# A hybrid attention and pooling layer on eight cores: forget-gate rows in two buffers issued by GpSimd, with a new order of events

## What was changed

The 512 KB row of head n is loaded straight into one of two score buffers, `e_sb[n % 2]`, and VectorE's `shift` reads and writes it in place; `cb` is gone, so the memory taken is the same. GpSimd issues these loads instead of SyncE. Row n waits for the `turn` of head n-2 instead of the `shift` of head n-1, and `shift` no longer waits for the `turn` of head n-1. Besides, `ORDER` is replaced by another order of the same events, which all engines follow; this also changes which ring slot and which PSUM bank each event gets. The list is cut here to its beginning, its first heads and its last ones.

```diff
--- before.py
+++ after.py
@@ -63,61 +63,61 @@
 ORDER = """
-xsplit0.0 l0 v0.0:0 xload0.0 s0 l1 s1 xsplit0.1 xsplit0.2 xsplit0.3 l4 s4 xload0.1 xload0.2 xload0.3 l5 s5 l2
-xload0.4 xload0.5 l3 xload0.6 s2 v0.1:0 v0.2:0 v0.3:0 xsplit0.4 xsplit0.5 s3 xsplit0.6 xsplit0.7 square0 square1
-square2 xload0.7 smalls v0.0:1 v0.1:1 v0.2:1 tload0 tload1 tload2 v0.3:1 v0.0:2 tload3 v0.0:3 v0.1:2 v0.1:3 v0.2:2
-xload1.0 v0.2:3 square3 xload1.1 xload1.2 xload1.3 v0.3:2 l8 v0.3:3 consts v0.0:4 v0.0:5 v0.1:4 tload4 k0.0:0 k0.0:1
...
-v1.3:2 v1.3:3 v1.3:4 cload0 scores0 v1.3:5 v1.3:6 v1.3:7 l25 shift0 exp0 s25 l24 s21 s20 l23 s23 l26 k1.0:1 k1.0:2
-k1.0:3 k1.0! kst1.0 u0.0:0 u0.0:1 turn0 turned0 s24 cload1 l22 s22 v1.3! u0.0:2 u0.0:3 k1.1:0 u0.0! k1.1:1 k1.1:2
-k1.1:3 k1.1! l27 s27 s26 values0 l28 s28 u0.1:0 u0.1:1 u0.1:2 u0.1:3 u0.1! collect0 unorm0 slide0.0 pool0 u1.0:0
-u1.0:1 u1.0:2 u1.0:3 scores1 l29 s29 l30 plsplit0 shift1 u1.0! l34 s34 u1.1:0 u1.1:1 u1.1:2 u1.1:3 u1.1! k2.0:0 l33
-l31 s31 s30 kst1.1 k2.0:1 k2.0:2 k2.0:3 l36 unorm1 s33 l32 s36 s32 slide1.0 u2.0:0 k2.0! u2.0:1 exp1 turn1 q1.0:0
-scores2 slide1.1 turned1 u2.0:2 u2.0:3 u2.1:0 u2.1:1 cload2 pool1 shift2 l35 s35 plsplit1 u2.1:2 u2.1:3 exp2 u2.0!
-u2.1! l37 s37 l38 l39 s38 kst2.0 unorm2 s39 q1.0:1 l40 s40 slide2.0 l41 s41 slide2.1 slide2.2 q1.0:2 l43 q1.0:3
...
-k7.0:2 k7.0:3 k7.0! k7.1:0 gated0.4 kst7.0 zt2.0! l105 s105 cload14 k7.1:1 gated4.6 k7.1:2 l103 k7.1:3 l108 turn13
-l106 l118 l111 values12 pt1.0:0 k7.1! pt1.0! kst7.1 l117 s104 collect12 s103 s106 turned13 l109 op0.0:0 l112
-scores14 shift14 late0 op0.0:1 op0.0:2 l114 s107 s111 l116 s108 l110 l121 s109 s117 op0.0:3 exp14 op0.0:4 l113
-op0.0:5 op0.0:6 s112 s110 values13 l115 collect13 turn14 cload15 s115 turned14 op0.0:7 op1.0:0 l119 s114 s113 l124
-oa0.0 scores15 shift15 s118 op1.0:1 s116 s119 l125 l120 zs3 oa0.1 l128 op1.0:2 op1.0:3 s121 exp15 s120 p_split l122
-op1.0:4 s124 values14 l126 s128 s122 l123 s123 s126 collect14 l132 s132 op1.0:5 op1.0:6 l130 zt3.0:0 zt3.0! l133
...
+xload0.0 xsplit0.0 l0 s0 xload0.1 xload0.2 l1 xsplit0.1 xsplit0.2 s1 l2 s2 l4 xsplit0.3 xsplit0.4 s4 xsplit0.5
+xload0.3 l3 s3 xload0.4 xload0.5 tload0 xsplit0.6 xsplit0.7 xload0.6 xload0.7 l5 s5 tload1 tload2 tload3 v0.0:0
+v0.1:0 v0.2:0 v0.3:0 v0.0:1 v0.1:1 v0.2:1 v0.3:1 smalls square0 xload1.0 square1 l9 square2 square3 k0.0:0 k0.0:1
+v0.0:2 v0.0:3 v0.1:2 v0.1:3 v0.2:2 v0.2:3 v0.3:2 v0.3:3 v0.0:4 v0.0:5 v0.1:4 consts k0.0:2 v0.1:5 xload1.1 k0.0:3
...
+l23 v1.3:3 qt0.0! v1.3:4 v1.3:5 s20 s23 u0.0:0 k1.0:0 k1.0:1 k1.0:2 scores0 l25 shift0 v1.3:6 v1.3:7 l24 s24 u0.0:1
+u0.0:2 u0.0:3 s25 k1.0:3 exp0 l22 v1.3! turn0 turned0 scores1 u0.0! k1.0! s22 k1.1:0 k1.1:1 l27 kst1.0 s27 cload0
+u0.1:0 u0.1:1 u0.1:2 u0.1:3 l26 s26 u0.1! k1.1:2 k1.1:3 unorm0 l28 u1.0:0 u1.0:1 u1.0:2 l33 shift1 u1.0:3 u1.1:0
+cload1 slide0.0 k1.1! l32 pool0 u1.1:1 u1.1:2 u1.1:3 plsplit0 s32 l29 l30 s28 s29 kst1.1 l34 s34 values0 s33 s30
+u1.0! l31 collect0 s31 k2.0:0 k2.0:1 k2.0:2 u1.1! k2.0:3 k2.0! unorm1 q1.0:0 l37 s37 u2.0:0 u2.0:1 slide1.0 slide1.1
+exp1 turn1 u2.0:2 u2.0:3 turned1 pool1 scores2 u2.1:0 shift2 l35 s35 l36 s36 plsplit1 kst2.0 u2.0! u2.1:1 u2.1:2
+u2.1:3 u2.1! l42 s42 exp2 l38 unorm2 scores3 slide2.0 slide2.1 slide2.2 s38 q1.0:1 q1.0:2 q1.0:3 l41 s41 l39 s39
...
+turn12 turned12 l104 s104 l107 s107 collect11 s100 k7.1:0 pt1.0:0 k7.1:1 k7.1:2 k7.1:3 exp13 pt1.0! k7.1! kst7.0
+kst7.1 values12 l102 s102 l106 l127 collect12 op0.0:0 s106 op0.0:1 l126 l105 s127 zt2.0:0 zt2.0! s126 turn13
+turned13 l112 s105 l108 s112 scores14 shift14 l109 s108 s109 l124 s124 l113 exp14 l110 gated4.6 op0.0:2 s110 op0.0:3
+l111 op0.0:4 s111 values13 l115 s115 op0.0:5 op0.0:6 op0.0:7 l114 s113 l118 s114 s118 op0.0! l116 s116 scores15
+shift15 turn14 turned14 collect13 op1.0:0 zs3 op1.0:1 l122 cload15 oa0.0 oa0.1 oa1.0 late0 l119 s119 op1.0:2 op1.0:3
+l125 l132 l121 exp15 s121 l135 s122 s135 l120 s120 oa1.1 op1.0:4 op1.0:5 s125 l130 l133 l123 values14 zt3.0:0
...
 """
@@ -349,8 +349,8 @@
         k_st = [sb("k_st0", [P, 2, S], F32R)]
         k1_region = place[0]
         k_st.append(sb("k_st1", [P, 2, S], F32R))
-        e_sb = sb("e_sb", [P, S])
-        cb = sb("cb", [P, S])
+
+        e_sb = [sb("e_sb0", [P, S]), sb("e_sb1", [P, S])]
         q_region = place[0]
         q_st = sb("q_st", [P, HEADS, 2, P], F32R)
         pt_region = place[0]
@@ -445,7 +445,7 @@
         x_in = [[sem(f"x_in{j}_{c}") for c in range(len(X_CHUNKS[j]))] for j in range(XPARTS)]
         w0_in = [sem(f"w0_in{n}") for n in range(V0_SLOTS)]
         w_in = [sem(f"w_in{j}") for j in range(RING + LATE_RING)]
-        cb_in = sem("cb_in")
+        cb_in = [sem("cb_in0"), sem("cb_in1")]
         gpost_in, xown_in = sem("gpost_in"), sem("xown_in")
         p_in = sem("p_in")
         c8_stored = sem("c8_stored")
@@ -587,13 +587,6 @@
 
                     sp.wait_ge(c8_ready, 1)
                     sp.dma_start(c8_dram, c8[:]).then_inc(c8_stored, 16)
-                elif e == ("cload", 0):
-                    sp.wait_ge(c8_stored, 16)
-                    sp.dma_start(cb[:], c8_dram[0:1, :].broadcast_to([P, S])).then_inc(cb_in, 16)
-                elif e[0] == "cload":
-                    n = e[1]
-                    sp.wait_ge(s_shifted, n)
-                    sp.dma_start(cb[:], c8_dram[n:n + 1, :].broadcast_to([P, S])).then_inc(cb_in, 16)
                 elif e == ("late", 0):
                     done(sp, LAST_X)
                     sp.dma_start(p_raw[:], p_own).then_inc(p_in, 16)
@@ -834,7 +827,7 @@
                     for q in range(2):
                         if n:
                             pe.wait_ge(t_lo, 2 * (n - 1) + q + 1)
-                        turn_blocks(tp[:, 4 * q:4 * q + 4], [e_sb[:, b * P:(b + 1) * P] for b in range(4 * q, 4 * q + 4)])\
+                        turn_blocks(tp[:, 4 * q:4 * q + 4], [e_sb[n % 2][:, b * P:(b + 1) * P] for b in range(4 * q, 4 * q + 4)])\
                             .then_inc(t_ready, 1)
                 elif e[0] == "values":
                     n = e[1]
@@ -974,7 +967,7 @@
                     n = e[1]
                     s = slice(n % 2, n % 2 + 1)
                     act.wait_ge(s_shifted, n + 1)
-                    act.activation(e_sb[:], e_sb[:], ACT.Exp, bias=neg_max[:, s], scale=-1.0, accum_out=den[:, n:n + 1])\
+                    act.activation(e_sb[n % 2][:], e_sb[n % 2][:], ACT.Exp, bias=neg_max[:, s], scale=-1.0, accum_out=den[:, n:n + 1])\
                        .then_inc(e_done, 1)
                 elif e[0] == "turned":
                     n = e[1]
@@ -1006,6 +999,17 @@
                     act.activation(mix_ssq[:, 2:3], mix_ssq[:, 2:3], ACT.Sqrt, bias=eps_sb[:], scale=1.0 / D)\
                        .then_inc(mix_rms, 1)
                     act.activation(warm[:, 1:2], eps_sb[:], ACT.Tanh)
+
+        @block.gpsimd
+        def _(pool):
+            for e in SCRIPT:
+                if e[0] == "cload":
+                    n = e[1]
+                    if n == 0:
+                        pool.wait_ge(c8_stored, 16)
+                    if n >= 2:
+                        pool.wait_ge(t_ready, 2 * (n - 1))
+                    pool.dma_start(e_sb[n % 2][:], c8_dram[n:n + 1, :].broadcast_to([P, S])).then_inc(cb_in[n % 2], 16)
 
         @block.vector
         def _(dve):
@@ -1189,11 +1193,8 @@
                     n = e[1]
                     s = slice(n % 2, n % 2 + 1)
                     dve.wait_ge(s_ready, n + 1)
-                    dve.wait_ge(cb_in, 16 * (n + 1))
-                    if n:
-                        dve.wait_ge(t_ready, 2 * n)
-
-                    dve.tensor_tensor_reduce(e_sb[:], sc[:], cb[:], -SCALE, 3e38, ALU.add, ALU.min, neg_max[:, s])\
+                    dve.wait_ge(cb_in[n % 2], 16 * (n // 2 + 1))
+                    dve.tensor_tensor_reduce(e_sb[n % 2][:], sc[:], e_sb[n % 2][:], -SCALE, 3e38, ALU.add, ALU.min, neg_max[:, s])\
                        .then_inc(s_shifted, 1)
                 elif e[0] == "zs":
                     g = e[1]
```

More of the change, by code:

```diff
@@ L65 @@
 ORDER = """
-xsplit0.0 l0 v0.0:0 xload0.0 s0 l1 s1 xsplit0.1 xsplit0.2 xsplit0.3 l4 s4 xload0.1 xload0.2 xload0.3 l5 s5 l2
-xload0.4 xload0.5 l3 xload0.6 s2 v0.1:0 v0.2:0 v0.3:0 xsplit0.4 xsplit0.5 s3 xsplit0.6 xsplit0.7 square0 square1
-square2 xload0.7 smalls v0.0:1 v0.1:1 v0.2:1 tload0 tload1 tload2 v0.3:1 v0.0:2 tload3 v0.0:3 v0.1:2 v0.1:3 v0.2:2
-xload1.0 v0.2:3 square3 xload1.1 xload1.2 xload1.3 v0.3:2 l8 v0.3:3 consts v0.0:4 v0.0:5 v0.1:4 tload4 k0.0:0 k0.0:1
-k0.0:2 k0.0:3 tload5 tload6 tload7 v0.1:5 v0.2:4 v0.2:5 v0.3:4 v0.3:5 rinv0 l12 v0.0:6 v0.0:7 v0.1:6 xsplit1.0
@@ L71 @@
[L71 to L75, removed]
@@ L76 @@
-q0.0:2 halo v1.0:3 v1.0:4 v1.0:5 f_log l17 s17 masks v1.0:6 v1.0:7 v1.0! v1.1:0 v1.1:1 q0.0:3 q0.0:4 f_turn f_sum
-q0.0:5 v1.1:2 v1.1:3 l18 s18 v1.1:4 v1.1:5 v1.1:6 v1.1:7 v1.2:0 l16 s16 k0.1! cstore q0.0:6 q0.0:7 v1.2:1 l20 kst0.0
```

(67 more changed lines are left out.)

## The program it belongs to

```python
SEQ, D_MODEL, ATTN_HEADS, HEAD_DIM, PLE_DIM = 1024, 1024, 16, 64, 256     # one layer, one batch, float32
POOL_WINDOWS = (2, 4, 8, 16)                                              # 4 groups of 256 channels

hn = rms_norm(x, norm_pre)
q, k, v, z_attn, f_logit, u_pool, z_pool = split(hn @ w_in)               # 1024 each, f_logit 16
log_f = log_sigmoid(f_logit + b_f)

# forgetting attention, per head, causal
c = cumsum(log_f, axis=1)
s = (q @ k.T) / sqrt(64) + c[query] - c[key]
attn = softmax(where(mask, s, -inf)) @ v
attn = attn * silu(z_attn)

# trailing means over 2/4/8/16 positions, minus the token, a 256x256 map per group, a scale
pool = multi_scale_pool(u_pool, w_pool, pool_scale) * silu(z_pool)

mix = concatenate([attn, pool]) @ w_out
h = x + rms_norm(mix, norm_post)
out = h + sigmoid(h @ w_pg) * (p @ w_pe)
```

## The kernel as it stood

| | us |
|---|---|
| median of the timed runs (355.82 to 356.35) | 356.08 |
| the profiled execution's own time | 355.88 |
| its span on the slowest core | 354.3 |
| spans of the eight cores | 350.3 to 354.3 |
| TensorE busy | 334.4 |
| VectorE busy | 245.8 |
| ScalarE busy | 211.9 |
| mean DMA rate over the span | 167 GB/s |

### Its profile

How to read it: one execution, slowest core, us unless ns; L and a number is a source line. 1 busy time by engine, 2 the same in 40 slices (tenths; PEclk the granted TensorE clock), 3 DMA queues, 4 the chain that set the end, 5 groups by cost and what they waited for, 6 DMA issues and landing times.

```text
span 354.3 us, 5411 instructions; the slowest of 8 cores (350.3 to 354.3 us)
## 1 busy us (share of the span) xinstructions
PE 334.4 (94%) x2040; PEld 293.8 (83%) x2040; DVE 245.8 (69%) x449; ACT 211.9 (60%) x395; POOL 0.2 (0%) x4
## 2 busy tenths in 40 slices
PE   8699999999996999999999999999999996998895
PEld 8588999999885788988998888899898885866665
DVE  2629464856786699945755595476548897999895
ACT  3669756656554678534553484346536656778892
POOL 0000000000000000000000000000000000000000
PEclk9899999999998999999999999999999999999999
...
GB/s 176 302 318 327 238 52 138 111 106 129 121 185 80 159 283 155 150 89 65 123 162 39 127 233 93 145 31 150 148 112 126 219 144 180 297 260 311 365 171 59
DMA packets 29001, 59.13 MB, mean 167 GB/s; under 512 B 3328, under 2 KB 3968, under 8 KB 28976
## 3 DMA queue, kind: packets, MB, share of 16 engines
...
## 4 chain that ended last, share of the span: by engine, by line
PE 79%; DMA 10%; DVE 6%; ACT 3%; issue 2%; SPq 1%
PE pj L631 19%; PE pj L644 16%; PE pj L641 16%; DMA w_raw<-w 8%; PE pv L850 4%; PE tp L653 4%; DVE w_l L1098 3%; PE pj L638 3%; PE pj L635 2%; DMA x_raw<-xq 2%; PE pj L751 2%; PE sc L825 2%; PE sc L631 2%; PE sc L826 2%; PE sc L644 1%
## 5 line engine op out<-in xcount | busy, mean ns | idle before, releaser
L1098 DVE TENSOR_TENSOR w_l<-w_raw,w_h 128x512 fp32r<-128x512 f32 (+1 forms) x152 | 99.2, 685 | 29.1 <-ACT w_h L857 28.3
L857 ACT ACTIVATE w_h<-w_raw 128x512 fp32r<-128x512 f32 (+1 forms) x152 | 89.8, 626 | 29.0 <-DMA w_raw<-w 28.1
L631 PE MATMUL pj<-w_h,x_hl 128*128 128x256 f32 (+2 forms) x248 | 78.4, 316 | 4.1 <-ACT x_hl L930 3.4
L644 PE MATMUL pj<-w_l,x_hl 128*128 128x256 f32 (+2 forms) x228 | 70.3, 308 | 0.0
L641 PE MATMUL pj<-w_h,x_hl 128*128 128x256 f32 (+2 forms) x228 | 70.3, 308 | 0.0
L631 PEld LDWEIGHTS pj<-w_h,x_hl 128*128 128x128 f32 x248 | 47.8, 193 | 6.5 <-ACT x_hl L930 3.6
L631 PE MATMUL pj<-x_hl,w_h 128*128 128x512 f32 x120 | 47.8, 398 | 0.0
L644 PEld LDWEIGHTS pj<-w_l,x_hl 128*128 128x128 f32 x228 | 43.6, 191 | 2.7 <-DVE w_l L1098 0.6
L641 PEld LDWEIGHTS pj<-w_h,x_hl 128*128 128x128 f32 x228 | 43.8, 192 | 1.8 <-issue 0.2
L641 PE MATMUL pj<-x_hl,w_l 128*128 128x512 f32 x92 | 35.9, 390 | 0.0
L644 PE MATMUL pj<-x_hl,w_h 128*128 128x512 f32 x92 | 35.9, 390 | 0.0
...
## 6 DMA issues: line engine op xcount, KB each, us to landing
w_raw<-w SPq DMA_DIRECT2D x148, 256.0 KB, 3.9
cb<-c_scratch SPq DMA_DIRECT2D x16, 512.0 KB, 5.2
tok<-x_tok SPq DMA_DIRECT2D x8, 512.0 KB, 12.1
x_raw<-xq SPq DMA_DIRECT2D x8, 256.0 KB, 9.1
x_raw<-xq SPq DMA_DIRECT2D x4, 512.0 KB, 15.1
...
gpost_b<-g_post SPq DMA_DIRECT2D x1, 512.0 KB, 9.1
x_own<-x_tok SPq DMA_DIRECT2D x1, 512.0 KB, 9.8
```

Of the source, the lines that this page charges most:

```text
L631: pe.matmul(dst, a_h, b_h, start=start, stop=False)
L644: return pe.matmul(dst, a_h, b_l, start=False, stop=stop)
L857: return act.activation(dst, src, ACT.Copy, scale=scale)
L1098: dve.tensor_tensor(slot_at(w_l, m), slot_at(w_raw, m), f32(slot_at(w_h, m)), ALU.subtract).then_inc(w_lo, 1)
```

## Measured

Slower: a run takes 2.3% more time than it did.

The changed kernel takes 363.73 us in the median of 11 runs, against 355.84 us for the kernel before in runs beside it. The ratio is 1.023 with a 95% interval of 1.019 to 1.027: slower by about 8 us, and whether by more than 2% the interval leaves open.

A forecast was written before the change was run, and what follows sets the result against it. TensorE, busy 334.4 of 354.3 us, was taken to bound the kernel, leaving only its gaps. Gains of 1 + 2 + 0.5 + 1 = 4.5 us, less 2 us, gave 356.1 - 2.5 = 353.6 us, between 347.5 and 359.5 us.

The forecast's parts named there:

- TensorE bounds the kernel and only its gaps can change: TensorE is busy 334.4 us of the 354.3 us span, no matmul is removed; only gaps of about 20 us can shrink.
- The gains of the new order, 4.5 us at best: Sum of four gains in TensorE's gaps: 1 + 2 + 0.5 + 1 us.
- the wait for x: TensorE's 3.4 us wait for the first pieces of x; an earlier issue of that load may give about 1 us.
- the wait ahead of a turn: The 3.0 us wait for e_sb before the turn of head 1; 2 us counted as heads can overlap.
- the wait ahead of a scores product: The 3.0 us ahead of a scores matmul, with no named releaser; 0.5 us counted.
- the last row: Moving the last row load out of the stretch from 300 us with full DMA engines may return 1 us.
- a loss of about 6 us between 300 and 350 us: TensorE's loss late in the kernel before, mostly to weights, with DMA engines full until 335 us.
- some 1,500: Count of events in the new order, which was expected to open gaps of its own, of 0.5 to 3 us.
- The row loads are not what holds anything: Rows land 5.2 us after issue in the median, and no wait in the trace is put down to cb.
- The 2 us taken off for new gaps and for the other queue: Deduction of 2 us for gaps opened by the new order and sixteen 512 KB loads coming from another queue.
- Freeing SyncE from its waits: SyncE no longer waits for the shift of the head before, so weight loads behind a row go out earlier.
- The way to the other side named in the prediction: GpSimd's rows land late or slow weights; TensorE waits 0.6 us per head, 364 us; chance of over 2% slower 0.08.

## Looking back

### Why the prediction was wrong

The prediction was 353.6 us, faster by 2.5 us, within 347.5 to 359.5 us. The kernel took 363.73 us, slower by 2.3% (1.9 to 2.7%).

**The main cause.** The forget-gate rows, sixteen loads of 512 KB, delay the weight loads that TensorE needs next. With 14 of these loads left out of the changed kernel it took 347.5 us instead of 363.73 us, and the eight cores lay within 2.2 us (343.6 to 345.8 us) instead of 13.2 us (349.7 to 362.9 us). The kernel before has the same rows, and with 15 of them left out, along with SyncE's waits for them, it gained only about 3 us. So it is not the rows by themselves that make the change a loss, but that in the new arrangement and order they cost about 16 us instead of 3 us. Between 190 and 240 us a weight landed after 4.7 to 7.7 us on the eight cores of the changed kernel, after 2.8 to 3.3 us without the rows, and after 3.3 to 4.2 us in the kernel before. On the slowest core two weight loads issued 0.43 us behind a row took 8.56 and 8.44 us, and TensorE waited about 3.3 us behind each. The Trainium skill, page "DMA: Bandwidth & Descriptors", section "Issuing engines are not separate DMA queues", says that loads of different engines run on the same 16 DMA engines and interleave. The trace agrees: rows of GpSimd's queue delayed weights of SyncE's queue, and with the rows moved to ScalarE's queue the ratio to the kernel before was still 1.015, with a weight load of 8.38 us behind the turn of the same head.

**TensorE bounds the kernel and only its gaps can change: right in the first half, wrong in the second.** TensorE's instructions are the same, but its busy time is not. On the slowest core it rose from 334.4 to 338.6 us, and the idle time from 19.9 to 24.3 us, so the loss stands in both by about half. The idle part has a plain place, 7.0 us between 180 and 240 us, where the kernel before had none; gains elsewhere took some of it back. Without the rows the busy time of the eight cores was 332.6 to 333.6 us, so this part of the loss goes with the rows too. The clock does not explain it: the granted clock was 0.94 instead of 1.00 between 210 and 240 us, in a stretch with gaps, but over the whole span it was 0.991 after and 0.989 before. What lengthens the busy time stays open.

**The gains of the new order, 4.5 us at best: right in size, by luck.** The four terms were 1 us for the wait for x, 2 us for the wait ahead of a turn, 0.5 us for the wait ahead of a scores product and 1 us for the last row. With the rows left out of both kernels the changed one takes 347.5 us and the one before 352.2 us, a gain of 4.7 us, but not from these terms. The wait ahead of the scores of head 14, priced lowest, gave most: it fell from 3.0 to 0.6 us on all eight cores. The 3.0 us ahead of a turn were a case of one core; on the other seven that wait was at most 1.2 us before. The last row went out at 304.44 us instead of 305.55 us, still in the stretch where the DMA engines are full, so its term gave nothing that shows. The prediction also gave TensorE a loss of about 6 us between 300 and 350 us, mostly to weights; the trace of the kernel before has 4.7 us of idle time there, and names a weight for 0.5 us of it. And the order has 987 events, not some 1,500.

**"The row loads are not what holds anything": the step that failed.** It was read from the fact that no wait was put down to the row. That tells that no engine waits for the row; it does not tell what the row does to others. The cost of a transfer can stand under the name of another, here as a wait of ScalarE for a weight and of TensorE for ScalarE. With the rows and SyncE's waits for them out, the kernel before gained too, by a ratio of 0.992 (0.988 to 0.996), about 3 us. The delay itself is in the trace of the kernel before: on each of its cores four or five rows had a weight load issued within 1.5 us behind them, and these loads took 5.1 to 7.8 us (a core's median). In the changed kernel nine rows have one, at 5.3 to 7.3 us. So a row does not slow the weight behind it more than it did; it happens about twice as often, and on the slowest core twice at a weight that TensorE needed at once.

**The 2 us taken off for new gaps and for the other queue: the term that was mis-sized.** Measured, with the gain of 4.7 us in the sum, the rows cost about 16 us instead of 3 us, that is 12 to 13 us more. Two things share it. The two buffers issued by GpSimd with the order of before took 358.28 to 361.60 us in four executions, against about 355 us for the kernel before: roughly 4 us, with an interval of the ratio (0.998 to 1.034) that leaves the size loose. The other 4 us of the loss come in with the new order; that is a difference of two runs, as the new order with one row buffer and the rows on SyncE at their old places was not run. The changed kernel is faster without rows and more open to them.

**Freeing SyncE from its waits: a real wait, and no gain in sum.** SyncE stood 18.9 us in waits for a shift in the kernel before. With the new order and the rows issued by SyncE at the turns, it waited 100.1 us for them and the kernel took 388.5 to 393.5 us. But the wait that was taken away may also have kept rows away from urgent weights; this is argued and not shown. In the changed kernel the two rows that were read went out 0.30 us behind the end of a turn, at whatever moment that fell.

**The way to the other side named in the prediction** was rows that land later or slow the weight loads beside them, ending at 364 us, and slower weights are what happened. The price was nearly right, for another reason than the one in its sum: 0.6 us in each of 16 heads is 9.6 us, which with 353.6 us makes 363.2 us. On the slowest core TensorE waited 7.9 us in five waits for high parts of weights, 6.5 us of it in two, and its busy time grew by 4.2 us. The rows did not land much later: 5.2 to 6.6 us on the eight cores, against 4.9 to 7.2 us before. The fault was to give this way a small chance although the rows showed 512 KB beside 256 KB loads that land in 3.9 us.

**What stays open.** When a row went out only after the next two weights had been split, two executions took 358.75 and 360.82 us (ratio 1.014, interval 0.997 to 1.031), and the weights between 190 and 240 us landed after 3.7 us on the slowest core. That closed the gaps there, but 8 to 10 rows on each core still had another weight load close behind. So the moment of issue may be a part of the cause; how large a part, where the rest lies, and how much of it is the contention of cores with each other, was not settled. Nor was what GpSimd's software queue adds over ScalarE's: 1.023 (1.019 to 1.027) against 1.015 (1.011 to 1.019), in different comparisons.
